# First layer's differential attention: the mix of weights and values as three split products, with one buffer of flipped weights

## The chip, the cores and the metric

The kernel runs on one core of one Trainium2 chip. The metric is the device time of one launch in microseconds. A core has five engines that run side by side, each through its own list of instructions in order: TensorE (PE, matmuls), VectorE (DVE), ScalarE (ACT), GpSimd (POOL) and SyncE (SP, which here only starts DMA transfers). They meet through semaphores alone. An engine that waits holds back everything behind the wait in its own list.

## The reference, cut to what matters

The program is a two-layer decoder block (differential attention, cross-attention, a gated feed-forward part, then dilated attention and the same two again) followed by a second block with a mixture of experts. The change lies in the first part, the differential attention of layer 0: 512 tokens, 8 heads, each with two score matrices (c = 0, 1) over 64 channels and 128 value channels.

```
s = jnp.einsum('bqhce,bkhce->bhcqk', q_blk, k) * (E ** -0.5)
s = s - slopes * dist
p = jax.nn.softmax(s, axis=-1)
attn = p[:, :, 0] - lam_full * p[:, :, 1]
return jnp.einsum('bhqk,bkhe->bqhe', attn, v)
...
o = rms_norm(o, subln) * (1.0 - lambda_init)
return o.reshape(B, S, D) @ w_o
```

Everything is float32. The change touches the last einsum, `attn` times `v`.

## The kernel before, in words

**Split products.** Most matmuls of the kernel work on pairs of tiles: a high part (the value rounded to the type `fp32r`, float32 at reduced precision) and a low part (what the rounding left). `triple` (L2444) sums three products: high x high, low x high, high x low. For a weight tile, ScalarE writes the high part (`high`, L882 and L883, two halves) and GpSimd the low part (`low`, L765 and L768). A unit is a weight slice of 1024 rows and 256 columns; there are two slots for units, so unit u + 2 is split after unit u has been used.

**The attention.** 32 items (8 heads h, 4 query blocks i, item n = 4h + i) pass through the engines as a pipeline written by hand: every engine has a function `diff_step(n)`, and step n holds work of several items. The projections of the next pairs of heads are made in the same steps, in quarters of a unit (`quarter`, L2494; 40 quarters, three for two steps, the last in step 25). A group of three units (role 0 queries, 1 keys, 2 values) serves two heads. After step 26 the quarters are gone and seven steps (27 to 32 and 35) have one slice of the first output projection each (`first_out`, six matmuls) as filler.

What is in step n on each engine, in this order:
- TensorE (L2609): in even steps the scores of items n and n + 1; the quarters; in steps 27 to 32 and 35 `first_out`; for n = 4h + 6 the product of head h (`diff_head`, stage 0, L2572), for n = 4h + 7 its mean of squares (L2577); then the flip of item n - 2: four 128x128 transposes of its weights `d_e` into the one bank `D_TURN` (`diff_flip`, L2556).
- ScalarE (L978): the two exponentials of item n (L947); for each finished half unit the store of the high part of queries or keys (`diff_store`, L938), and after the second half first the `high` of unit u + 2; the copy of the flipped weights of item n - 2 into `d_pt` (`diff_copy`, L955); three pieces of the norm of a head (steps 4h + 6, + 7, + 8).
- VectorE (L1691): the scores of item n, with bias and maximum (L1672), and the scaling of the maximum (L1676); the normalising and mixing of item n - 1 (L1682 to L1688); for each finished half unit the low part of queries or keys (L1636) or the copy of values (`diff_values`, L1660); in steps 4h + 8 and 4h + 9 the two pieces of the norm (L1705, L1709).
- GpSimd only makes the low parts of weight units, about 2.4 us for each half.

The product of a head is four float32 matmuls, 128x128 against 128x512 (`d_v` is stationary, `d_pt` moves). `d_pt` has two buffers, one for each parity of h. TensorE waits for `d_ptr` (the copies by ScalarE) before the product and before each flip, since a flip overwrites the bank that the copy reads. The finished head is normalised, split (`ah` by ScalarE, `al` by VectorE) and feeds the output projection; `al_ready` also holds back the product of the next head, which uses the same bank `D_OUT`.

Of the kernel before, what the change touches and what calls it, by code (L numbers as in the profile page):

```python
# [17 lines left out]
F32 = mybir.dt.float32  # L18
F32R = mybir.dt.float32r
I32 = mybir.dt.int32  # L20
ALU = mybir.AluOpType
# [3 lines left out]
P = 128  # L25
# [106 lines left out]
def program(nc, a, out):  # L132

    with ExitStack() as ctx:  # L134
        base = (nc.sbuf_base + 31) // 32 * 32

        def at(name, kb, shape, dt=F32):

            return nc.alloc_sbuf_tensor_at(name, shape, dt, offset=base + int(kb * 1024))
# [33 lines left out]
        d_k = at("d_k", A0 + 8, [P, 2, 2, T], F32R)  # L173
        d_ql = [at(f"d_ql{n}", kb, [P, T], F32R) for n, kb in enumerate((197.5, 199.5, 203.75, 205.75))]
        d_kl = [at(f"d_kl{n}", kb, [P, T], F32R) for n, kb in enumerate((201.5, 104, 110, 112))]
        d_v = at("d_v", A0 + 16, [P, 2, TT, UC])
        d_bias = at("d_bias", A0 + 24, [P, ZW])
        d_t = at("d_t", A0 + 27.5, [P, 2, 2, T])
        d_e = at("d_e", A0 + 35.5, [P, 3, T])
        d_e1 = at("d_e1", A0 + 41.5, [P, 3, T])  # L180
        d_o = at("d_o", A0 + 47.5, [P, T])
        d_sq = at("d_sq", A0 + 49.5, [P, T])
        d_pt = at("d_pt", 0, [P, 2, TT, T])

        l_q = at("l_q", A0, [P, 2, 3, T])
        l_k = at("l_k", A0 + 12, [P, 2, 3, T])
# [172 lines left out]
        b_sum = sem("b_sum")  # L359
        route_in, r_step, r_act, p_mm, p_step = (sem(n) for n in ("route_in", "r_step", "r_act", "p_mm", "p_step"))  # L360
        first_in, line_in = [wa_in, lbias_in, zc_out], route_in
        d_split, SPLITS_BEFORE = l_ah, 2 * DIFF_H
        l_split, COPIES_BEFORE = d_ptr, DIFF_H * TT
        e_in = [tables_in, p_in, lam_in, zc_out, wa_in, zs_out, lbias_in]
        spill_in = [sem("spill_in0"), sem("spill_in1")]
# [146 lines left out]
        def slot_of(u):  # L512
            assert u.step % 2 == 0
            return u.base % 2
# [358 lines left out]
        def _(act):  # L873
# [18 lines left out]
            def bank(j):  # L892
                return ps[:, j]

            def done(u, j):

                act.wait_ge(chunk_done, (u * 2 + (j + 1)).v)
# [37 lines left out]
            def diff_store(u, role, j):  # L935
                g = u.base // 3
                done(u, j)
                act.activation((d_q, d_k)[role][:, g % 2, j], bank(j), ACT.Copy,  # L938
                               scale=1.0 if role else 1 / DIFF_SLOPES[2 * g + j]).then_inc(d_split, 1)

# [9 lines left out]
            def diff_copy(n):  # L950
                h, i = n // TT, n % TT
                act.wait_ge(d_tr, n + 1)
                if i == 0 and h >= 2:
                    act.wait_ge(d_pv, h - 1)
                act.activation(d_pt[:, h % 2, :, i * P:(i + 1) * P],  # L955
                               ps[:, D_TURN].rearrange("p (k q) -> p k q", k=TT), ACT.Copy).then_inc(d_ptr, 1)

            def diff_head(h, stage):
# [19 lines left out]
            def diff_step(n):  # L978
                if n < DIFF_ITEMS:
                    diff_exp(n)  # L980
                    for u, role, q in diff_units(n):
                        if q == 1 and role < 2:
                            diff_store(u, role, 0)
                        if q == 3:
                            done(u, 1)
                            high(u + 2)
                            if role < 2:
                                diff_store(u, role, 1)
                if 2 <= n < DIFF_ITEMS + 2:
                    diff_copy(n - 2)  # L990
                for stage, after in enumerate((6, 7, 8)):
                    if n >= after and (n - after) % TT == 0:
                        diff_head((n - after) // TT, stage)
# [617 lines left out]
        def _(dve):  # L1611
            def bank(j):
                return ps[:, j]

            def done(u, j):
                dve.wait_ge(chunk_done, (u * 2 + (j + 1)).v)

            def own(sem_, value):

                dve.wait_ge(sem_, value.v if isinstance(value, Lin) else value)  # L1620
# [10 lines left out]
                              ).then_inc(second_lo, 1)  # L1631
            def diff_low(u, role, j):
                g = u.base // 3
                dve.wait_ge(d_split, 4 * g + 2 * role + j + 1)
                low, high_part = (d_ql, d_kl)[role][2 * (g % 2) + j], (d_q, d_k)[role][:, g % 2, j].bitcast(F32)
                dve.scalar_tensor_tensor(out=low[:], in0=bank(j), scalar=1.0 if role else 1 / DIFF_SLOPES[2 * g + j],  # L1636
                                         in1=high_part, op0=ALU.mult, op1=ALU.subtract).then_inc(drained[slot_of(u)], 1)
# [18 lines left out]


            def diff_values(u, j):
                done(u, j)
                dve.tensor_copy(d_v[:, u.base // 3 % 2, 2 * j:2 * j + 2, :], bank(j).rearrange("p (t n) -> p t n", t=2)  # L1660
                                ).then_inc(drained[slot_of(u)], 1)

            def diff_score(n):
                h, i, b = n // TT, n % TT, n % 2
                if n == 0:
                    dve.wait_ge(tables_in, 32)
                dve.wait_ge(d_qk, 2 * n + 2)
                if n >= 2:
                    dve.wait_ge(d_exp, 2 * n - 2)
                dve.memset(idle, 0.0)  # L1670
                for c, from_ in enumerate(score_banks(n)):
                    dve.tensor_tensor_reduce(d_t[:, b, c], ps[:, from_], d_bias[:, ZC - P * i:ZC - P * i + T],  # L1672
                                             1.0, TAKEN, ALU.add, ALU.max, accum_out=mx[:, b, c:c + 1]
                                             ).then_inc(d_scored, 1)
                own(d_scored, 2 * n + 2)
                dve.tensor_scalar(negm[:, b, 0:2], mx[:, b, 0:2], -0.125 * DIFF_SLOPES[h], None, ALU.mult  # L1676
                                  ).then_inc(d_negm, 1)

            def diff_mix(n):
# [8 lines left out]
                dve.scalar_tensor_tensor(out=d_e[:, e], in0=d_e1[:, e], scalar=rec[:, b, 1:2], in1=d_e[:, e],  # L1688
                                         op0=ALU.mult, op1=ALU.add).then_inc(d_mix, 1)

            def diff_step(n):  # L1691
                if n < DIFF_ITEMS:
                    diff_score(n)
                if 1 <= n <= DIFF_ITEMS:
                    diff_mix(n - 1)
                if n < DIFF_ITEMS:
                    for u, role, q in diff_units(n):
                        if role == 2 and q % 2:
                            diff_values(u, q // 2)
                        elif q % 2:  # L1700
                            diff_low(u, role, q // 2)
                if n >= 8 and (n - 8) % TT == 0:
                    h = (n - 8) // TT
                    dve.wait_ge(d_ln, 2 * h + 2)
                    dve.tensor_tensor(t2[:, 0], d_o[:], ps[:, D_OUT], ALU.mult).then_inc(d_on, 1)  # L1705
                if n >= 9 and (n - 9) % TT == 0:
                    h = (n - 9) // TT
                    dve.wait_ge(ah_ready, h + 1)
                    dve.tensor_tensor(al[:, h], ps[:, D_OUT], ah[:, h].bitcast(F32), ALU.subtract).then_inc(al_ready, 1)  # L1709
# [191 lines left out]
            def after_attention(layer):  # L1901
# [38 lines left out]
                def cross_scale(i):  # L1940
                    n = TT * layer + i
                    dve.wait_ge(x_exp, 4 * n + 4)
                    dve.reciprocal(rec[:, i % 2, 0:4], sums[:, i % 2, 0:4]).then_inc(x_rec, 1)
                    own(x_rec, n + 1)
                    for h in range(4):
                        dve.tensor_scalar(x_e[i][:, h * M:(h + 1) * M], x_e[i][:, h * M:(h + 1) * M],
                                          rec[:, i % 2, h:h + 1], None, ALU.mult).then_inc(x_mix, 1)
# [480 lines left out]
        def _(pe):  # L2428
# [15 lines left out]
            def triple(dst, stat_h, stat_l, mov_h, mov_l, first, last):  # L2444

                pe.matmul(dst, stat_h, mov_h, start=first, stop=False)  # L2446
                pe.matmul(dst, stat_l, mov_h, start=False, stop=False)  # L2447
                return pe.matmul(dst, stat_h, mov_l, start=False, stop=last)  # L2448
# [107 lines left out]
            def diff_flip(n):  # L2556
                pe.wait_ge(d_mix, n + 1)
                if n >= 1:
                    pe.wait_ge(d_ptr, n)
                for k in range(TT):  # L2560
                    tr = flip(ps[:, D_TURN, k * P:(k + 1) * P], d_e[:, n % 3, k * P:(k + 1) * P])
                tr.then_inc(d_tr, 1)

            def diff_head(h, stage):
                if stage == 0:
                    if h % 2 == 0:
                        emptied(pe, Lin(3 * (h // 2) + 2))
                    pe.wait_ge(d_ptr, 4 * h + 4)
                    if h >= 1:
                        pe.wait_ge(al_ready, h)  # L2570
                    for k in range(TT):
                        mm = pe.matmul(ps[:, D_OUT], d_v[:, h // 2 % 2, k, h % 2 * P:(h % 2 + 1) * P], d_pt[:, h % 2, k, :],  # L2572
                                       start=k == 0, stop=k == TT - 1)
                    mm.then_inc(d_pv, 1)
                else:
                    pe.wait_ge(d_osb, 2 * h + 2)
                    pe.matmul(ps[:, D_OUT], mean_p, d_sq[:], start=True, stop=True).then_inc(d_st, 1)  # L2577
# [677 lines left out]
```

## Time and profile before

| | us |
|---|---|
| median of 3 runs | 2596.34 (2595.29 to 2596.63) |
| the profiled execution | 2595.48 |
| its span, first to last instruction | 2593.7 |
| TensorE busy | 2547.4 (98%) |
| VectorE busy | 1092.5 (42%) |
| ScalarE busy | 1037.7 (40%) |
| GpSimd busy | 1022.1 (39%) |

The span is what lies between the first and the last instruction of the profiled execution. The granted clock of TensorE has a mean of 0.996 of full speed. The attention of layer 0 runs from about 35 to 240 us. Durations of matmuls in the timeline include the time in which a matmul leaves the array while the next has begun; the distance of two starts tells what one costs in a row of them.

### The profile page before, as it was taken

Reading aid. Unit: us, or ns where it says so; the run is one execution under the profiler, and the core shown is the slowest. Engines: PE = TensorE matmul, PEld = TensorE weight load, DVE = VectorE, ACT = ScalarE, POOL = GpSimd, SP = SyncE. Lnnn points to the kernel's source line nnn. Section 1 sums busy time; section 2 is a strip of 40 time slices with the busy share of each in tenths; the row PEclk is TensorE's granted clock in tenths of the full one; section 3 lists DMA queues with packets and bytes.
Section 4 is the critical chain, followed back from the end, with each engine's and each line's share of the span. In section 5 each row is a group of like instructions: output and inputs, shape, how many; then the busy total and the mean of one; then the engine's idle time right before and its main releaser. Section 6 shows DMA issues by size and latency. Waiting matters only on the chain. (4 is left out here: it accounts for less than half of the span.)

```text
span 2593.7 us, 36213 instructions
## 1 busy us (share of the span) xinstructions
PE 2547.4 (98%) x14144; PEld 2045.8 (79%) x14144; DVE 1092.5 (42%) x2244; ACT 1037.7 (40%) x1671; POOL 1022.1 (39%) x484
## 2 busy tenths in 40 slices
PE   9999999999999999999999999999999999999998
PEld 8776887888888888888887877888885887788555
DVE  5667325443225132322337346333145844524324
ACT  4555443423235243434444344323236335534222
POOL 3222543544445333322332424444442333544341
PEclk9999999999999999999999999999999999999999
DMA  5121322433333522222221312333322323225687
GB/s 168 66 66 51 129 98 68 119 98 97 98 89 115 171 82 66 66 71 77 66 81 66 114 61 75 96 94 97 98 85 66 127 72 103 64 74 207 253 325 299
DMA packets 300984, 279.80 MB, mean 108 GB/s; under 512 B 19102, under 2 KB 280623, under 8 KB 300452
## 3 DMA queue, kind: packets, MB, share of 16 engines
q1 hardware_dynamic: 292036, 270.03, 32.5%
q0 software_dynamic: 8784, 7.68, 0.9%
q8 instruction: 104, 1.70, 0.3%
q14 instruction: 44, 0.36, 0.0%
q10 hardware_dynamic: 16, 0.03, 0.0%
HBM read 302.50 MB, written 24.67 MB: 126 GB/s over the span
## 5 line engine op out<-in xcount | busy, mean ns | idle before, releaser
L765 POOL TENSOR_TENSOR wl<-raw,wh 128x1024 fp32r<-128x1024 f32 (+1 forms) x189 | 447.2, 2366 | 1392.8 <-ACT wh L882 1369.8
L2446 PE MATMUL ps<-xh,wh 128*128 128x512 f32 x1672 | 666.0, 398 | 9.5 <-POOL wl L768 3.2
L2448 PE MATMUL ps<-xl,wh 128*128 128x512 f32 x1672 | 653.1, 391 | 0.0
L2447 PE MATMUL ps<-xh,wl 128*128 128x512 f32 x1672 | 652.1, 390 | 0.0
L768 POOL TENSOR_TENSOR wl<-raw,wh 128x1024 fp32r<-128x1024 f32 (+1 forms) x189 | 477.7, 2527 | 0.0
L882 ACT ACTIVATE wh<-raw 128x1024 fp32r<-128x1024 f32 (+1 forms) x186 | 193.3, 1039 | 512.2 <-PE ps L2448 506.3
L2446 PEld LDWEIGHTS ps<-xh,wh 128*128 128x128 f32 x1672 | 314.4, 188 | 88.3 <-issue 15.0
L2448 PEld LDWEIGHTS ps<-xl,wh 128*128 128x128 f32 x1672 | 314.3, 188 | 67.6
L2447 PEld LDWEIGHTS ps<-xh,wl 128*128 128x128 f32 x1672 | 314.6, 188 | 61.5 <-issue 0.2
L2446 PE MATMUL ps<-ah,wh 128*128 128x512 f32 x608 | 240.6, 396 | 4.3 <-DVE X L1811 2.9
L2448 PE MATMUL ps<-al,wh 128*128 128x512 f32 x608 | 236.8, 390 | 0.0
L2447 PE MATMUL ps<-ah,wl 128*128 128x512 f32 x608 | 236.7, 389 | 0.0
L2446 PE MATMUL ps<-wh,xh 128*128 128x256 f32 x672 | 196.5, 292 | 0.0
L2447 PE MATMUL ps<-wh,xl 128*128 128x256 f32 x672 | 192.0, 286 | 0.0
L2448 PE MATMUL ps<-wl,xh 128*128 128x256 f32 x672 | 192.0, 286 | 0.0
L883 ACT ACTIVATE wh<-raw 128x1024 fp32r<-128x1024 f32 (+1 forms) x186 | 190.7, 1025 | 0.0
L2446 PEld LDWEIGHTS ps<-ah,wh 128*128 128x128 f32 x608 | 114.1, 188 | 36.0 <-issue 9.4
L2446 PEld LDWEIGHTS ps<-wh,xh 128*128 128x128 f32 x672 | 130.9, 195 | 5.7 <-issue 4.7
L2448 PEld LDWEIGHTS ps<-al,wh 128*128 128x128 f32 x608 | 114.1, 188 | 24.1
L2447 PEld LDWEIGHTS ps<-ah,wl 128*128 128x128 f32 x608 | 114.2, 188 | 23.8 <-issue 1.0
L2447 PEld LDWEIGHTS ps<-wh,xl 128*128 128x128 f32 x672 | 131.0, 195 | 0.6 <-issue 0.5
L2448 PEld LDWEIGHTS ps<-wl,xh 128*128 128x128 f32 x672 | 130.8, 195 | 0.0
(427 smaller groups left out, 3570.3 us busy)
## 6 DMA issues: line engine op xcount, KB each, us to landing
raw<-in_ffn_w_in SPq DMA_DIRECT2D x88, 512.0 KB, 5.0
e_w<-in_w_experts SPq DMA_DIRECT2D x29, 1536.0 KB, 11.3
raw<-in_dil_w_qkv SPq DMA_DIRECT2D x72, 512.0 KB, 4.5
raw<-in_w_in SPq DMA_DIRECT2D x42, 512.0 KB, 4.7
raw<-in_xatt_w_kv SPq DMA_DIRECT2D x32, 512.0 KB, 4.4
raw<-in_ffn_w_out SPq DMA_DIRECT2D x32, 512.0 KB, 4.1
raw<-in_diff_w_qkv SPq DMA_DIRECT2D x22, 512.0 KB, 4.7
raw<-in_xatt_w_q SPq DMA_DIRECT2D x16, 512.0 KB, 4.5
```

What stands on the lines that cost most here:

```text
L765: pool.tensor_tensor(wl[:, s, 0:4, 0:n], raw[:, s, 0:4, 0:n], wh[:, s, 0:4, 0:n].bitcast(F32), ALU.subtract)
L768: pool.tensor_tensor(wl[:, s, 4:8, 0:n], raw[:, s, 4:8, 0:n], wh[:, s, 4:8, 0:n].bitcast(F32), ALU.subtract).then_inc(lo_done, 1)
L882: act.activation(wh[:, s, 0:4, 0:n], raw[:, s, 0:4, 0:n], ACT.Copy).then_inc(hi_done, 1)
L883: act.activation(wh[:, s, 4:8, 0:n], raw[:, s, 4:8, 0:n], ACT.Copy).then_inc(hi_done, 1)
L2446: pe.matmul(dst, stat_h, mov_h, start=first, stop=False)
L2447: pe.matmul(dst, stat_l, mov_h, start=False, stop=False)
L2448: return pe.matmul(dst, stat_h, mov_l, start=False, stop=last)
```

## The change

The product of a head becomes three split products for each of the four key blocks. Four parts belong to it:
- values: ScalarE stores their high part (`d_v`, now `fp32r`) through `diff_store` with role 2, VectorE then subtracts it from the bank to get the low part (`d_vl`, which lies in chunks 6 and 7 of `ah` and `al`, not in use then). VectorE's copy of the values goes.
- weights: ScalarE's copy writes `d_pt` as `fp32r`; VectorE gets a new instruction for each item, `diff_weights` (the flipped weights in the bank minus the high part, into `d_pl`). It stands in step n + 3 for item n, between the scores of item n + 3 and the mixing of item n + 2.
- `d_pt` has one buffer in place of two; the copy of a head's first item waits for the product of the head before.
- TensorE waits for `d_plow` (the low parts by VectorE) where it waited for `d_ptr`.

```diff
-        d_v = at("d_v", A0 + 16, [P, 2, TT, UC])
+        d_v = at("d_v", A0 + 16, [P, 2, TT, UC], F32R)
+        d_vl = [[x[:, 6 + n].rearrange("p (t n) -> p t n", t=2) for x in (ah, al)] for n in range(2)]
-        d_pt = at("d_pt", 0, [P, 2, TT, T])
+        d_pt, d_pl = (at(name, kb, [P, TT, T], F32R) for name, kb in (("d_pt", 0), ("d_pl", 8)))
...
             def diff_store(u, role, j):
                 g = u.base // 3
                 done(u, j)
+                if role == 2:
+                    act.activation(d_v[:, g % 2, 2 * j:2 * j + 2, :], bank(j).rearrange("p (t n) -> p t n", t=2), ACT.Copy
+                                   ).then_inc(d_split, 1)
+                    return
...
-                if i == 0 and h >= 2:
-                    act.wait_ge(d_pv, h - 1)
-                act.activation(d_pt[:, h % 2, :, i * P:(i + 1) * P],
+                if i == 0 and h >= 1:
+                    act.wait_ge(d_pv, h)
+                act.activation(d_pt[:, :, i * P:(i + 1) * P],
...
-                        if q == 1 and role < 2:
+                        if q == 1:
                             diff_store(u, role, 0)
                         if q == 3:
                             done(u, 1)
                             high(u + 2)
-                            if role < 2:
-                                diff_store(u, role, 1)
+                            diff_store(u, role, 1)
...
             def diff_values(u, j):
-                done(u, j)
-                dve.tensor_copy(d_v[:, u.base // 3 % 2, 2 * j:2 * j + 2, :], bank(j).rearrange("p (t n) -> p t n", t=2)
-                                ).then_inc(drained[slot_of(u)], 1)
+                g = u.base // 3
+                dve.wait_ge(d_split, 6 * g + 4 + j + 1)
+                dve.tensor_tensor(d_vl[g % 2][j], bank(j).rearrange("p (t n) -> p t n", t=2),
+                                  d_v[:, g % 2, 2 * j:2 * j + 2, :].bitcast(F32), ALU.subtract
+                                  ).then_inc(drained[slot_of(u)], 1)
...
+            def diff_weights(n):
+                i = n % TT
+                dve.wait_ge(d_ptr, n + 1)
+                part = slice(i * P, (i + 1) * P)
+                dve.tensor_tensor(d_pl[:, :, part], ps[:, D_TURN].rearrange("p (k q) -> p k q", k=TT),
+                                  d_pt[:, :, part].bitcast(F32), ALU.subtract).then_inc(d_plow, 1)
+
             def diff_step(n):
                 if n < DIFF_ITEMS:
                     diff_score(n)
+                if 3 <= n < DIFF_ITEMS + 3:
+                    diff_weights(n - 3)
                 if 1 <= n <= DIFF_ITEMS:
                     diff_mix(n - 1)
...
             def diff_flip(n):
                 pe.wait_ge(d_mix, n + 1)
                 if n >= 1:
-                    pe.wait_ge(d_ptr, n)
+                    pe.wait_ge(d_plow, n)
...
-                    pe.wait_ge(d_ptr, 4 * h + 4)
+                    pe.wait_ge(d_plow, 4 * h + 4)
...
-                        mm = pe.matmul(ps[:, D_OUT], d_v[:, h // 2 % 2, k, h % 2 * P:(h % 2 + 1) * P], d_pt[:, h % 2, k, :],
-                                       start=k == 0, stop=k == TT - 1)
+                        cols = slice(h % 2 * P, (h % 2 + 1) * P)
+                        mm = triple(ps[:, D_OUT], d_v[:, h // 2 % 2, k, cols], d_vl[h // 2 % 2][k // 2][:, k % 2, cols],
+                                    d_pt[:, k, :], d_pl[:, k, :], k == 0, k == TT - 1)
```

The rest of the diff renumbers semaphores that are used again later (`l_ah`, `x_rec`).

## Rows read from the trace of the kernel before

**Rows 1.** Page, busy time (share of the span) and instructions of each engine.
```profile
PE 2547.4 (98%) x14144; PEld 2045.8 (79%) x14144; DVE 1092.5 (42%) x2244; ACT 1037.7 (40%) x1671; POOL 1022.1 (39%) x484
```
**Rows 2.** Windows: stretch, length, busy us of PE PEld DVE ACT POOL, clock, DMA.
```profile
127.00:180.00 53.00, 53.00 (x294) 41.04 (x293) 34.12 (x90) 31.59 (x63) 14.26 (x6) 1.00 0.19 61
205.00:233.00 28.00, 24.63 (x112) 15.54 (x110) 18.91 (x59) 18.81 (x40) 0.00 (x0) 1.00 0.11 38
```
**Rows 3.** Timeline of TensorE around one head's product: start us, us, engine, line, operation.
```profile
100.14 0.39 PE L2447 MATMUL ps<-xh,wl 128*128 128x512 f32 x1
100.36 0.39 PE L2448 MATMUL ps<-xl,wh 128*128 128x512 f32 x1
100.59 3.59 PE L2572 MATMUL ps<-d_pt,d_v 128*128 128x512 f32 x8
104.02 0.60 PE L2442 MATMUL ps<-const,d_e 128*128 128x128 f32 x4
```
**Rows 4.** Groups of instructions by line and shape, 0 to 520 us: busy us, mean ns.
```profile
L1688 DVE SCALAR_TENSOR_TENSOR d_e<-d_e,small,d_e 128x512 f32<-128x512 f32 x32 | 24.1, 752 | 3.4
L1792 DVE TENSOR_TENSOR X<-xh,xl 128x512 f32<-128x512 f32 x16 | 17.5, 1136 | 0.0
L1709 DVE TENSOR_TENSOR al<-ps,ah 128x512 fp32r<-128x512 f32 x8 | 5.5, 684 | 2.8 <-ACT ah L976 2.8
L955 ACT ACTIVATE d_pt<-ps 128x512 f32<-128x512 f32 x32 | 19.0, 593 | 31.6 <-PE ps L2442 31.6
```
**Rows 5.** Instructions at tile `d_e`, one line: durations in ns, min/median/max.
```profile
L1685 DVE TENSOR_SCALAR d_e<-d_e,small x32: 476/478/2392, 41.7 to 225.0; 128x512 f32<-128x512 f32 x32
```
**Rows 6.** Timeline, steps 1 to 3, four engines.
```profile
45.14 0.69 DVE L1660 COPY d_v<-ps 128x512 f32<-128x512 f32 x1 [2.04 <-PE ps L2448]
46.19 1.04 ACT L883 ACTIVATE wh<-raw 128x1024 fp32r<-128x1024 f32 x1
48.73 2.39 POOL L768 TENSOR_TENSOR wl<-raw,wh 128x1024 fp32r<-128x1024 f32 x1
55.08 0.16 DVE L1682 RECIPROCAL small<-small 128x2 f32<-128x2 f32 x1
55.42 0.60 PE L2442 MATMUL ps<-const,d_e 128*128 128x128 f32 x4
```
**Rows 7.** Timeline, step 13, three engines.
```profile
116.46 0.68 DVE L1705 TENSOR_TENSOR t<-d_o,ps 128x512 f32<-128x512 f32 x1
116.83 2.40 POOL L768 TENSOR_TENSOR wl<-raw,wh 128x1024 fp32r<-128x1024 f32 x1
118.41 0.85 DVE L1676 TENSOR_SCALAR small<-small 128x2 f32<-128x2 f32 x1
118.98 0.60 PE L2442 MATMUL ps<-const,d_e 128*128 128x128 f32 x4
119.17 0.15 DVE L1682 RECIPROCAL small<-small 128x2 f32<-128x2 f32 x1
```
**Rows 8.** Timeline, steps 25 and 26, four engines.
```profile
198.42 0.69 DVE L1660 COPY d_v<-ps 128x512 f32<-128x512 f32 x1 [1.91 <-PE ps L2448]
199.61 1.04 ACT L883 ACTIVATE wh<-raw 128x1024 fp32r<-128x1024 f32 x1
201.18 3.70 PE L2572 MATMUL ps<-d_pt,d_v 128*128 128x512 f32 x8 [0.79 <-ACT d_pt L955]
202.10 2.36 POOL L768 TENSOR_TENSOR wl<-raw,wh 128x1024 fp32r<-128x1024 f32 x1
```
**Rows 9.** Timeline, steps 30 to 34, VectorE and TensorE.
```profile
216.72 0.69 DVE L1672 CUSTOM_DVE_ANT_0 d_t<-ps,d_bias 128x512 f32<-128x512 f32 x1
219.72 0.69 DVE L1672 CUSTOM_DVE_ANT_0 d_t<-ps,d_bias 128x512 f32<-128x512 f32 x1
227.43 0.63 PE L2442 MATMUL ps<-const,d_e 128*128 128x128 f32 x4 [0.78 <-ACT d_pt L955]
229.61 3.67 PE L2572 MATMUL ps<-d_pt,d_v 128*128 128x512 f32 x8 [1.56 <-DVE al L1709]
```

More of the change, by code:

```diff
@@ L361, in program @@
         first_in, line_in = [wa_in, lbias_in, zc_out], route_in
-        d_split, SPLITS_BEFORE = l_ah, 2 * DIFF_H
+        d_split, SPLITS_BEFORE = l_ah, 3 * DIFF_H
+        d_plow, P_LOWS = x_rec, DIFF_H * TT
         l_split, COPIES_BEFORE = d_ptr, DIFF_H * TT
@@ L1633, in diff_low @@
                 g = u.base // 3
-                dve.wait_ge(d_split, 4 * g + 2 * role + j + 1)
+                dve.wait_ge(d_split, 6 * g + 2 * role + j + 1)
                 low, high_part = (d_ql, d_kl)[role][2 * (g % 2) + j], (d_q, d_k)[role][:, g % 2, j].bitcast(F32)
@@ L1943, in cross_scale @@
                     dve.reciprocal(rec[:, i % 2, 0:4], sums[:, i % 2, 0:4]).then_inc(x_rec, 1)
-                    own(x_rec, n + 1)
+                    own(x_rec, P_LOWS + n + 1)
                     for h in range(4):
```

## The prediction

> **What bounds the kernel now.** I read the busy shares of the page first: TensorE is busy for 98% of the span, no other engine for half of it [rows 1]. So a microsecond of matmul taken away should be a microsecond gained, unless TensorE then waits. The windows say where it would: from 127 to 180 us TensorE has no gap at all (53.00 of 53.00), with VectorE at 34.12; from 205 to 233 us, where the quarters are gone and only `first_out` is left as filler, TensorE stands still for 3.37 us of 28 and VectorE is busy for 18.91 of them [rows 2]. The page and the windows can't tell a gap of 0 that has 5 us to spare from one that has none, and the change moves waits. So I went through the timelines of all engines from 35 to 245 us, step by step, and noted for each flip and each product when TensorE came to it and when VectorE had passed the place where the new instruction stands.
>
> **The product on TensorE.** A head's product is eight records (two for a float32 matmul) from 100.59 to the flip at 104.02: 3.43 us. A split product of the same size costs the distance of two starts, 100.36 to 100.59, 0.23 us (0.2275 over ten of them) [rows 3]. Twelve of them: 2.73 us. Gain 0.70 us a head, 5.6 us for eight. What bounds this one: no less than 0.2275 each; a float32 record's 0.43 would be dearer than now (12 x 0.43 = 5.2 us), but the nearest rows have the same shape and type, so I take 0.23.
>
> The Trainium skill ("FP8 and Floating Point Precision", TensorE Precision Notes) says that true float32 takes four passes through the array; three in place of four would be 2.57 us, a gain of 0.86 us a head in place of 0.70. The rows have 3.43 us, 0.21 for each of 16 passes, and 0.23 for a split product, so the gain is less than a quarter. The skill also has ("TensorE: Matmul & The Clock Gate", Back-to-back issue gap) about 131 ns for each matmul of 512 columns in a sustained stream; 12 of them would be 1.57 us, and the sum below would come out 9.3 us lower, at 2593. This trace has 0.23 us in its longest streams, so it does not agree, and I give that no chance.
>
> **The copy of values that becomes a store and a subtraction.** VectorE's copy (0.69 us) and the subtraction (as L1709, 0.68 us [rows 4]) cost the same. ScalarE gets eight stores of about 0.59 us, and it has room (31.59 of 53 busy [rows 2]). What counts is place: the second half's store stands behind `high` of unit u + 2, two halves of about 1 us. VectorE, in order, waits there. In step 1 the copy stood at 45.14, `high` ends at 47.2 [rows 6], so the subtraction starts at 47.8: 2.6 us later. The same holds in steps 9, 17 and 25 (198.42, `high` to 200.6 [rows 8]).
>
> **The new subtraction, `diff_weights`, 32 times.** One operand in PSUM and one in SBUF, 512 elements: 0.68 us, next start 0.61 later, as L1709; bounds from 0.48 (L1685, one input, its median [rows 5]) to 1.14 (L1792, both inputs in SBUF), with 0.75 for L1688 between [rows 4]. While GpSimd runs, VectorE's scalings of SBUF tiles stop until GpSimd's instruction ends (L1676 takes 0.85 us in place of 0.17, up to 119.2, where L768 ends), but L1705, with one PSUM operand, keeps its 0.68 under the same L768 [rows 7]. So I take 0.68, not blocked.
>
> What matters is the order. `flip(n)`, TensorE's step n + 2, now needs `diff_weights(n - 1)`, VectorE's step n + 2, which stands behind the scores of item n + 2 and their L1676. Before, it needed only the copy one step back. In the periods of eight steps:
> - Step 3: by the late subtraction in step 1, scores of item 2 shift from 46.07 to 48.4; their L1676 then falls under L768 and waits until 51.1 [rows 6]. Item 3's scores end at 55.3, `diff_weights(0)` at 56.0; with 0.1 us for the semaphore `flip(1)` starts at 56.1 where it stood at 55.42: +0.7.
> - Step 13: `flip(11)` starts at 118.98, when VectorE is still behind L1676 until 119.17, the start of the next instruction. 119.17 + 0.69 + 0.14 = 120.0: +1.0 [rows 7]. The pattern is the same in steps 5 (flip at 66.33, VectorE free at 66.51) and 21 (171.64, 171.82): 3 x 1.0 us.
> - Steps 7 and 15: the need (133.55) and the flip, earlier by the gain (134.28 - 0.70), fall together: 0, with nothing to spare. Steps 10 and 18: the product at 100.59 needs `diff_weights(7)`, ready at 100.0 after the late values: 0, with 0.6 to spare. In the others 2 us and more are free.
>
> Up to the product of head 4 (step 22): four products -2.8, stalls 0.7 + 3 x 1.0 = +3.7, sum +0.9 us. TensorE has no gap to give them back to.
>
> **The tail, steps 22 to 35.** From here I went through the queues, each instruction starting when its engine and its semaphores allow, with the durations above. The clock below is that of the trace before, from the product of head 4 on.
> - Product of head 4: -0.70, so step 26 begins early. The last quarter is done at 197.7; ScalarE: exponentials to 198.0, `high` to 199.9, store of values to 200.5. VectorE: low part of values 200.55, `al` 201.15, scores of item 26 201.75 to 203.0, L1676 blocked by L768 until 203.8, `diff_weights(23)` to 204.45. The product of head 5 starts at 204.6, where it stood at 201.18 [rows 8]. TensorE has only the scores before it, done at 199.7: a hole of 4.9 us. This is the largest single term, +3.4 against the old clock.
> - `flip(24)` at 207.35 (-0.70 by the shorter product), `flip(25)` 210.6, `flip(26)` 214.35.
> - Items 27 to 31: a step of scores and mixing costs VectorE 3.0 us (216.72 to 219.72 [rows 9]), now 3.6, and 4.2 with a piece of the norm, while TensorE's filler of a step is 1.5 us. `diff_weights(26)` ends at 218.4 (norm piece L1705 and scores of item 29 ahead of it): `flip(27)` at 218.5, before 213.39. Product of head 6 at 222.7 (217.56), `flip(28)` 225.4 (220.99), `flip(29)` 228.7 (224.22), `flip(30)` 230.7 (226.05).
> - The end is a chain without filler: L1705 in step 32 waits behind `diff_weights(29)` and the mixing of item 31, to 232.75; `diff_weights(30)` to 233.35; `flip(31)` 233.5 (227.43); ScalarE's copy of item 31 behind the norm, to 234.75; VectorE `al`, then `diff_weights(31)` to 235.5; product of head 7 at 235.6 (229.61) [rows 9]: +6.0. It is 0.70 shorter: +5.3 at its end. The norm of head 7 and the rest of the projection follow with it.
>
> The other edits cost nothing: the single `d_pt` buffer makes ScalarE wait for the product of head h - 1 in front of the copy of item 4h, but TensorE does that product ahead of the flip that the copy waits for anyway; if it were not so it would show as ScalarE waiting for L2572. No DMA moves; TensorE's bank 0 or 1 is asked for again 5 us or more after the late subtraction of values.
>
> **Sum.** +0.9 + 5.3 = +6.2 us on the profiled execution, 2595.48 us (span 2593.7 and 1.8 around it): 2601.7. That execution is 0.86 below the median, so 2602.5 for the median. After the attention TensorE is bound by its own work again, so nothing gives the 6 us back.
>
> **The rivals.**
> 1. Only the cost on TensorE counts: the waits are hidden, gain 5.6 us, 2590.7. For it: 98% busy, no gap in most of the stretch, VectorE with 19 of 53 us free. Against it: in step 13 VectorE is behind L1676 when the flip comes. It needs an error in my reading of the order.
> 2. The holes in the first 22 steps don't come (VectorE finishes earlier than I place it, by 1 us), only the tail: 6.2 - 3.7 = +2.5, 2598.8.
> 3. The new subtraction is dearer: it runs as two SBUF inputs do (1.14) or is stopped by GpSimd. About twelve of them stand in front of a TensorE that waits (four stalls, eight steps of the tail): 12 x 0.45 = 5.4 us on top, 2607.9. For it: `d_pt` and `d_pl` are written in four pieces of 128, which no row has. Against it: the row of L1705 under L768. At the low bound, 0.48, the twelve give -2.4 us.
>
> On the side other than my forecast is rival 1; it decides if the waits cost less than 5.6 us minus the 5.2 that can be told apart.
>
> **The numbers.** About 0.2%, 5.2 us, is what a measurement can tell from no change: slower from 2601.5, faster below 2591.2. Forecast 0.55 (0.41 of it above 2601.5, 0.14 below); rival 1 0.10 (0.09 below 2591.2, 0.01 above); rival 2 0.17 (same); rival 3 0.18 (slower). Slower 0.59, same 0.32, faster 0.09. The range reaches from a bit below rival 2 to rival 3: 2597.5 to 2608.
>
> **What would show it.** After the change: records of L2572's split products with starts 0.23 apart and 2.7 us for a head; TensorE waiting for VectorE's new line before `flip` in steps 3, 5, 13 and 21 for 0.7 to 1.0 us; the largest hole, near 5 us, before the product of head 5 with VectorE's new line as its end; some 7 us of further holes from there to the product of head 7, the longest before `flip(27)` and `flip(31)`; the new line at 0.68 us. Wrong: no wait in step 13; the hole at head 5 under 2 us; a start distance other than 0.23; a wait of ScalarE for the product.

## The result, and the profile after

| | median us | lowest to highest | runs |
|---|---|---|---|
| before | 2595.99 | 2593.84 to 2596.63 | 6 |
| changed | 2606.83 | 2604.06 to 2610.49 | 6 |

The ratio is 1.0044, 95% interval 1.0031 to 1.0057: slower by 8 to 15 us. The forecast was 2602.5, range 2597.5 to 2608: the direction and the mechanism hold, the size came out at 10.8 us where 6.2 had been worked out. Most of the missing 4.6 us is a term that the sum did not have: TensorE's clock.

The profiled execution of the changed kernel is the fastest of its six (2604.06 us). Its page has the same busy time of TensorE as before [rows 1], 11 us more of VectorE, and a span 8.6 us longer:
```profile
span 2602.3 us, 36318 instructions
PE 2547.7 (98%) x14176; PEld 2052.9 (79%) x14176; DVE 1103.7 (42%) x2276; ACT 1041.1 (40%) x1679; POOL 1022.7 (39%) x484
```
"The same busy time" is already odd: the product should have saved 5.6 us. The windows (columns as in [rows 2]) say why. The stretch 127 to 180 now has a gap of 0.86 us, and in the tail the column behind POOL, the granted clock, is no longer 1.00:
```profile
127.00:180.00 53.00, 52.14 (x304) 42.68 (x303) 36.82 (x98) 32.16 (x64) 14.32 (x6) 1.00 0.19 61
205.00:233.00 28.00, 24.79 (x109) 17.63 (x110) 20.42 (x62) 16.28 (x38) 0.00 (x0) 0.88 0.12 39
```
The waits of TensorE between 0 and 260 us (who waited for whom: total us, times, longest) are led by the new VectorE line; before the change no wait of TensorE there was longer than the 1.56 us of [rows 9]:
```profile
PE ps L2458 <- DVE d_pl L1702: 7.4, 6, 2.2
PE ps L2462 <- DVE d_pl L1702: 6.1, 2, 4.7
PE ps L2594 <- ACT d_sq L972: 0.5, 2, 0.3
```
L2458 is the flip, L2462 the first of a split product, L1702 `diff_weights`. Its 32 instructions take what was assumed, 0.68 us:
```profile
L1702 DVE TENSOR_TENSOR d_pl<-ps,d_pt x32: 676/683/693, 55.0 to 238.1; 128x512 fp32r<-128x512 f32 x32
```

**Step 13** (timeline; answers to [rows 7]). GpSimd's L770 ends at 119.4, with it VectorE's scaling L1683; then comes the subtraction, then the flip. The flip before it stood 0.16 us later than in the kernel before, this one 1.17, so the step costs 1.0 us:
```profile
116.99 2.40 POOL L770 TENSOR_TENSOR wl<-raw,wh 128x1024 fp32r<-128x1024 f32 x1
118.57 0.85 DVE L1683 TENSOR_SCALAR small<-small 128x2 f32<-128x2 f32 x1
119.33 0.68 DVE L1702 TENSOR_TENSOR d_pl<-ps,d_pt 128x512 fp32r<-128x512 f32 x1
120.16 0.63 PE L2458 MATMUL ps<-const,d_e 128*128 128x128 f32 x4 [0.85 <-DVE d_pl L1702]
```

**Steps 25 and 26** (timeline; answers to [rows 8]). Read it as a chain: ScalarE's `high` (L885) to 201.0, the store of values (L941), VectorE's low part of them (L1666), the piece of the norm (L1725), scores, the scaling L1683 held until L770 ends at 204.8, `diff_weights(23)`, the product:
```profile
199.94 1.04 ACT L885 ACTIVATE wh<-raw 128x1024 fp32r<-128x1024 f32 x1
200.89 0.58 ACT L941 ACTIVATE d_v<-ps 128x512 fp32r<-128x512 f32 x1
201.50 0.69 DVE L1666 TENSOR_TENSOR al<-ps,d_v 128x512 fp32r<-128x512 f32 x1 [2.73 <-ACT d_v L941]
202.10 0.68 DVE L1725 TENSOR_TENSOR al<-ps,ah 128x512 fp32r<-128x512 f32 x1
202.42 2.36 POOL L770 TENSOR_TENSOR wl<-raw,wh 128x1024 fp32r<-128x1024 f32 x1
204.05 0.75 DVE L1683 TENSOR_SCALAR small<-small 128x2 f32<-128x2 f32 x1
204.72 0.68 DVE L1702 TENSOR_TENSOR d_pl<-ps,d_pt 128x512 fp32r<-128x512 f32 x1
205.45 0.79 PE L2462 MATMUL ps<-d_pt,d_v 128*128 128x512 f32 x1 [4.71 <-DVE d_pl L1702]
206.04 0.63 PE L2463 MATMUL ps<-d_pt,ah 128*128 128x512 f32 x1
206.47 0.63 PE L2464 MATMUL ps<-d_pl,d_v 128*128 128x512 f32 x1
208.93 0.40 PE L2462 MATMUL ps<-d_pt,d_v 128*128 128x512 f32 x1
209.16 0.39 PE L2463 MATMUL ps<-d_pt,al 128*128 128x512 f32 x1
```
The last five rows are the surprise. The product starts where it was forecast (204.6, once the 0.94 us by which head 4 already stood later are taken off 205.45). But its starts are 0.43 apart at first and 0.23 only from about 208.5 on. That is the clock: windows of 5 us have
```profile
200.00:205.00 5.00, 0.74 (x8) 0.25 (x4) 3.47 (x9) 2.11 (x5) 4.67 (x2) 0.99 0.00 0
205.00:210.00 5.00, 4.55 (x17) 3.66 (x17) 3.23 (x11) 1.36 (x4) 0.00 (x0) 0.67 0.63 210
220.00:225.00 5.00, 4.14 (x19) 2.85 (x20) 4.80 (x15) 2.69 (x8) 0.00 (x0) 0.69 0.00 2
240.00:245.00 5.00, 5.00 (x18) 3.82 (x17) 0.00 (x0) 1.09 (x2) 0.00 (x0) 0.76 0.00 0
```
Each comes with or behind a wait for L1702; in the 5 us before each, TensorE was busy for 0.74, 3.64 and 1.73 us. A start distance of 0.43 in place of 0.23 is the lower of the clock's two levels, 1.2 in place of 2.4 GHz; 0.67 is a mean over both. In the attention busy time stays the same (210.8 us from 35 to 250 before, 210.9 from 35 to 260.2 after): what the slow matmuls took longer, some 4 us, ate most of the product's 5.6.

**Where the loss is made.** The last matmuls of the attention (the first of `first_out` behind head 7 and the next) stand 10.2 us later than before, and this shift stays the same up to 2000 us. Behind that the clock is low for a while in both executions, in the same stages but not for the same time (mean of 2010 to 2030 us: 0.83 before, 0.94 after; 2100 to 2120: 0.91 and 0.83; 2130 to 2160: 0.89 and 0.94). The shift goes to 8.6, 10.1 and back to 8.6 us there, and that is the difference of the two spans. No line of the change touches these stages. So the 10.2 us in the attention are the number to explain.

### The profile page after: what moved, and what is told of

Its sections match the earlier page's. It is cut to its first block and busy times, and to the rows that moved or that the text cites. A ratio compares the mean times of both kernels' runs of the same rounds, so it can differ in the third digit from the quotient of the medians.

```text
span 2602.3 us, 36318 instructions
## 1 busy us (share of the span) xinstructions
PE 2547.7 (98%) x14176; PEld 2052.9 (79%) x14176; DVE 1103.7 (42%) x2276; ACT 1041.1 (40%) x1679; POOL 1022.7 (39%) x484
## 5 line engine op out<-in xcount | busy, mean ns | idle before, releaser
L2462 PE MATMUL ps<-xh,wh 128*128 128x512 f32 x1672 | 666.6, 399 | 9.1 <-POOL wl L770 2.3
L770 POOL TENSOR_TENSOR wl<-raw,wh 128x1024 fp32r<-128x1024 f32 (+1 forms) x189 | 477.8, 2528 | 0.0
L2462 PEld LDWEIGHTS ps<-xh,wh 128*128 128x128 f32 x1672 | 314.6, 188 | 88.0 <-issue 14.4
L2462 PE MATMUL ps<-ah,wh 128*128 128x512 f32 x608 | 240.5, 396 | 4.3 <-DVE X L1827 2.9
L2462 PE MATMUL ps<-wh,xh 128*128 128x256 f32 x672 | 195.5, 291 | 0.0
L885 ACT ACTIVATE wh<-raw 128x1024 fp32r<-128x1024 f32 (+1 forms) x186 | 190.6, 1025 | 0.0
L2462 PEld LDWEIGHTS ps<-ah,wh 128*128 128x128 f32 x608 | 114.3, 188 | 36.2 <-issue 9.4
L2462 PEld LDWEIGHTS ps<-wh,xh 128*128 128x128 f32 x672 | 129.8, 193 | 5.3 <-issue 4.3
```

The lines of the kernel that those rows point to most:

```text
L770: pool.tensor_tensor(wl[:, s, 4:8, 0:n], raw[:, s, 4:8, 0:n], wh[:, s, 4:8, 0:n].bitcast(F32), ALU.subtract).then_inc(lo_done, 1)
L885: act.activation(wh[:, s, 4:8, 0:n], raw[:, s, 4:8, 0:n], ACT.Copy).then_inc(hi_done, 1)
```

## The experiments

Each was timed against the kernel before on the same chip. Differences between kernels of one group are the safest; medians of the kernel before were 2596.49 (beside e1, e3, e4, e5), 2595.73 (beside e2, e6, e7, e8) and 2596.66 (beside e9, e10, e12).

| | median us | lowest to highest | ratio to before, 95% |
|---|---|---|---|
| e4_nolow | 2591.65 | 2589.26 to 2593.43 | 0.9974 to 0.9992 |
| e5_f32 | 2612.3 | 2610.66 to 2614.16 | 1.0052 to 1.008 |
| e3_store | 2605.16 | 2602.34 to 2605.66 | 1.0022 to 1.005 |
| e1_warm | 2628.86 | 2626.98 to 2629.03 | 1.0109 to 1.014 |
| e8_again | 2608.67 | 2605.68 to 2609.89 | 1.0031 to 1.0058 |
| e7_fill | 2602.08 | 2601.55 to 2603.04 | 1.0015 to 1.0034 |
| e2_first | 2601.94 | 2601.09 to 2603.56 | 1.0015 to 1.0034 |
| e6_both | 2601.31 | 2600.03 to 2602.22 | 1.0011 to 1.0029 |
| e9_half | 2592.35 | 2591.89 to 2594.2 | 0.9977 to 0.9995 |
| e10_half_late | 2596.27 | 2594.66 to 2597.53 | 0.999 to 1.0008 |
| e12_both_fill | 2597.01 | 2595.59 to 2598.4 | 0.9994 to 1.0012 |

### e4_nolow: the products without the new subtraction

```diff
-                if 3 <= n < DIFF_ITEMS + 3:
-                    diff_weights(n - 3)
...
-                    pe.wait_ge(d_plow, n)
+                    pe.wait_ge(d_ptr, n)
...
-                                    d_pt[:, k, :], d_pl[:, k, :], k == 0, k == TT - 1)
+                                    d_pt[:, k, :], d_pt[:, k, :], k == 0, k == TT - 1)
```


> The changed kernel without VectorE's subtraction for the weights, and with TensorE waiting for ScalarE's copy as before the change; the third product takes the high part again, so TensorE does as much as in the changed kernel. It leaves the low part of the weights out of the mix. Theory (the split products gain 0.70 us a head, the whole loss is the new instruction and its wait): no wait in steps 3, 5, 13 and 21, no fall of the clock between 200 and 245 us, and a gain over the kernel before of 4 to 5.6 us, 2590.5 to 2592. Rival (the products gain little, or the late values alone cost several microseconds): 2595 or more.

Measured: 2591.65, 4.8 us below the kernel before. The waits of TensorE from 35 to 250 us:
```profile
PE ps L2460 <- DVE al L1723: 3.8, 2, 2.2
PE ps L2456 <- ACT d_pt L961: 0.8, 1, 0.8
```
No wait before step 26; the 2.2 us are there. One point of the theory fails: the clock does fall after the two waits for `al` (0.69 from 200 to 205), so the late values alone can cause that. The gain of the product is real, and the new instruction with its wait is what turns it into a loss.

### e5_f32: all waits, but the float32 product

```diff
-                        mm = triple(ps[:, D_OUT], d_v[:, h // 2 % 2, k, cols], d_vl[h // 2 % 2][k // 2][:, k % 2, cols],
-                                    d_pt[:, k, :], d_pl[:, k, :], k == 0, k == TT - 1)
+                        mm = pe.matmul(ps[:, D_OUT], d_v[:, h // 2 % 2, k, cols].bitcast(F32),
+                                       d_pt[:, k, :].bitcast(F32), start=k == 0, stop=k == TT - 1)
```


> The changed kernel with everything that it stores, subtracts and waits for, but the product as four float32 matmuls on the high parts (the low parts are made and not used, so they are left out of the mix). Theory (the product's 0.70 us a head is really gained in the changed kernel, under all the waits): 4 to 5.6 us slower than the changed kernel, 2611 to 2612.5. Rival (in the changed kernel the shorter product only lengthens the wait behind it, so nothing of the 5.6 us is gained): within 1.5 us of 2606.8.

Measured: 2612.3, 5.5 us above the changed kernel's first runs (3.6 above e8_again, which ran in another group). The waits for the new line are those of the changed kernel, to the tenth:
```profile
PE ps L2458 <- DVE d_pl L1702: 7.4, 6, 2.2
PE ps L2589 <- DVE d_pl L1702: 6.1, 2, 4.7
```
A shorter product does not lengthen the wait behind it. The rival falls; the 3.6 us against e8_again are a little under the 4 expected.

### e1_warm and e7_fill: the holes filled

Both put dummy matmuls into four holes; e7_fill in its own words:
```diff
+            WARM_A, WARM_B, WARM_C, WARM_D = 20, 9, 9, 5
+            def fill_hole(bank, count):
+                for _ in range(count):
+                    pe.matmul(ps[:, bank, 0:P], ones[:], ones[:], start=True, stop=True)
...
+                if n == 27:
+                    pe.wait_ge(d_scored, 58)
+                    fill_hole(4, WARM_B)
+                if n == 31:
+                    pe.wait_ge(d_scored, 2 * DIFF_ITEMS)
+                    fill_hole(4, WARM_C)
                 pe.wait_ge(d_mix, n + 1)
...
+                    if h == 5:
+                        emptied(pe, Lin(3 * (h // 2) + 3))
+                        fill_hole(0, WARM_A)
+                    if h == 7:
+                        pe.wait_ge(d_scored, 2 * DIFF_ITEMS)
+                        fill_hole(5, WARM_D)
                     pe.wait_ge(d_plow, 4 * h + 4)
```


> The changed kernel, with dummy matmuls of ones in the four longest holes of TensorE in the tail: 20 before the product of head 5, 9 before the flip of item 27, 9 before the flip of item 31, 5 before the product of head 7. The waits stay as they are. Theory (a part of the loss is the clock: after the holes the granted clock falls and the next 3 us of matmuls run at half speed, 1.4 + 1.2 + 1.7 us by the trace of the changed kernel): the clock stays at 1.00 between 205 and 250 us, starts are 0.23 apart right after each hole, the holes end where they did, and the time falls by about 4 us, from 2606.8 to 2602.5. Its spread between runs shrinks too. Rival (only the waits cost; what the slow matmuls lose is hidden by the next wait): within 1 us of 2606.8.

Measured: 2628.86. The clock did stay at 1.00 from 200 to 262 us, but the time says nothing of what that is worth: my helper `keep_warm` was shadowed by one of the kernel's own, with 512 columns, and 20 of its matmuls (two records each) took 17.43 us:
```profile
200.55 17.43 PE L2795 MATMUL ps<-const 128*128 128x512 f32 x40
```


> What e1_warm was meant to be: there a helper of the same name further down took the place of mine, and its matmuls of 512 columns made the first hole 17 us long. Now the changed kernel with dummy matmuls of 128 columns, about 0.21 us each: 20 before the product of head 5, 9 before the flip of item 27, 9 before the flip of item 31, 5 before the product of head 7. The waits stay. Theory (the fall of the clock after the holes costs 1.4 + 1.2 + 1.7 us): the granted clock stays at 1.00 from 200 to 250 us, starts are 0.23 apart behind each hole, the holes end where they did, and the time is 3 to 4.5 us below that of the changed kernel run beside it. Rival (what the slow matmuls lose is hidden by the next wait): within 1 us of it.

Measured: 2602.08, 6.6 us below e8_again beside it and 4.8 below the changed kernel's first runs. The windows of 205 to 210 and 220 to 225 us:
```profile
205.00:210.00 5.00, 4.90 (x30) 4.07 (x28) 4.01 (x12) 1.79 (x5) 0.56 (x1) 1.00 0.63 206
220.00:225.00 5.00, 4.49 (x26) 3.03 (x25) 4.79 (x16) 2.80 (x8) 0.00 (x0) 1.00 0.01 2
```
The first fill ends 0.1 us before the product of head 5, and that product starts no later than without it (25.2 us behind the product of head 4 in both):
```profile
201.40 4.73 PE L2576 MATMUL ps<-ones 128*128 128x128 f32 x40
206.23 0.50 PE L2462 MATMUL ps<-d_pt,d_v 128*128 128x512 f32 x1
```
The clock stays, and the kernel that still waits everywhere is at the 2602.5 that the prediction had without a clock term. The gain over e8_again is more than the 3 to 4.5 us expected; that was worked out from the trace of the changed kernel's fastest run. The spread shrinks from 4.2 us (e8_again) to 1.5.

### e8_again: the changed kernel once more

> The changed kernel, unchanged, beside the others on the same chip. Both theories: 2604 to 2610 us, as in its first runs, about 10 us over the kernel before.

Measured: 2608.67. Its profile shows the same waits for L1702, but the clock fell otherwise: longer behind the first and the third hole (compare 0.67 and 0.76 above), and not at all behind the second (220 to 225: 1.00, where it was 0.69):
```profile
205.00:210.00 5.00, 3.90 (x9) 3.13 (x10) 3.88 (x12) 1.52 (x4) 0.42 (x1) 0.50 0.61 210
240.00:245.00 5.00, 5.00 (x13) 3.84 (x13) 0.00 (x0) 0.00 (x0) 0.00 (x0) 0.50 0.00 0
```
These two falls cost 2.3 and 2.6 us. The span is 4.7 us longer than the one profiled first (2607.0 against 2602.3). Of these, 0.7 had arisen ahead of head 4 and 0.9 in the tail; 1.6 came at 390 us, where the clock fell in this execution alone (390 to 395: 0.69 against 1.00), and the rest behind 2000 us. So the falls in the tail are only a part of the spread.

### e3_store: the values stored ahead of the weights

```diff
-                            done(u, 1)
-                            high(u + 2)
-                            diff_store(u, role, 1)
+                            if role == 2:
+                                diff_store(u, role, 1)
+                            done(u, 1)
+                            high(u + 2)
+                            if role < 2:
+                                diff_store(u, role, 1)
```


> The changed kernel, with ScalarE's store of the second half of values ahead of the high part of the next unit's weights, where it stood behind. Theory (the late values set the hole before the product of head 5, and the wait in step 3): VectorE's subtraction of values in step 25 starts 2 us earlier, the product of head 5 starts about 1.9 us earlier than in the changed kernel and the hole is 2.8 us in place of 4.7; the flip of item 1 no longer waits; with a smaller fall of the clock the time is 2 to 4 us lower, 2603 to 2605. Rival (the new subtraction of weights alone makes that hole, the values fit beside it): the hole stays at 4 us or more and the time within 1 us of 2606.8.

Measured: 2605.16, 1.7 below the changed kernel's first runs; the two intervals overlap, so the times do not show a gain, the trace does. The hole before the product of head 5 is 2.9 us in place of 4.7, close to the 2.8 worked out:
```profile
PE ps L2461 <- DVE d_pl L1705: 7.2, 6, 2.2
PE ps L2465 <- DVE d_pl L1705: 4.3, 2, 2.9
```
The flips still wait six times (the first for 0.3 us in place of 0.5), so "the flip of item 1 no longer waits" was wrong.

### e2_first and e6_both: the subtraction first in its step

```diff
+                if 3 <= n < DIFF_ITEMS + 3:
+                    diff_weights(n - 3)
                 if n < DIFF_ITEMS:
                     diff_score(n)
-                if 3 <= n < DIFF_ITEMS + 3:
-                    diff_weights(n - 3)
```


> The changed kernel, with VectorE's subtraction of weights at the start of its step, ahead of the scores of the step, where it stood behind them. The same instructions and waits. Theory (the loss is where the subtraction stands in VectorE's queue, behind the scores and their scaling, not its 0.7 us): no wait of TensorE in steps 3, 5, 13 and 21 (3.7 us), the product of head 5 starts 2 us earlier, the flips of items 27 to 31 earlier by a step's scores, 1.3 us; the time is 6 to 9 us below the changed kernel, 2598 to 2601. Rival (VectorE is simply full in the tail, the order only moves the wait from the flips to the scores): no more than the 3.7 us of the early steps, 2603 or more.

Measured: 2601.94, 6.7 below e8_again. The flips' waits fall from six to three, all in the tail:
```profile
PE ps L2462 <- DVE d_pl L1702: 5.2, 2, 3.8
PE ps L2458 <- DVE d_pl L1702: 4.9, 3, 2.1
```
So the four early waits (3.7 us) were a matter of place alone; the tail was only partly so (the hole before head 5 went from 4.7 to 3.8 us). The waits before the flip of item 31 (2.1) and the product of head 7 (1.4) do not care where in the step the subtraction stands: there are no scores there to be behind.

In this order L1702 also runs under GpSimd, nine times, and takes 680 to 693 ns there:
```profile
115.53 2.41 POOL L770 TENSOR_TENSOR wl<-raw,wh 128x1024 fp32r<-128x1024 f32 x1
115.75 0.69 DVE L1702 TENSOR_TENSOR d_pl<-ps,d_pt 128x512 fp32r<-128x512 f32 x1
```

> The order of e2_first and ScalarE's store of the values ahead of the high part of weights, together. Theory (two separate causes: place of the subtraction, late values): the hole before the product of head 5 is under 1.5 us, the clock doesn't fall there, and the time is 1.5 to 3 us below e2_first, at or just above the kernel before, 2595 to 2599. Rival (the values cost nothing once the subtraction stands first): as e2_first.

Measured: 2601.31, 0.6 below e2_first, which the runs alone can't tell from nothing. It fits the trace: the hole before head 5 is still 3.1 us, 0.7 shorter than in e2_first, and the clock falls as it does there (0.66 from 200 to 205 us in both):
```profile
199.70 0.50 PE L2465 MATMUL ps<-d_pt,d_v 128*128 128x512 f32 x1 [3.09 <-DVE d_pl L1705]
198.96 0.69 DVE L1705 TENSOR_TENSOR d_pl<-ps,d_pt 128x512 fp32r<-128x512 f32 x1 [1.08 <-ACT d_pt L961]
```
My expectation (under 1.5 us) missed that with the subtraction first its own input is late: ScalarE's copy of item 23 stands behind `high`. One queue's order was mended, the next one's showed.

### e12_both_fill: order and clock together

The edits of e6_both and the fills of e7_fill, with 13, 7, 9 and 5 matmuls.

> e6_both with dummy matmuls of 128 columns in its holes (13 before the product of head 5, 7 before the flip of item 27, 9 before the flip of item 31, 5 before the product of head 7). Theory (two terms that add: the waits, and the clock that falls after them): the clock stays at 1.00, and the time is 3 to 4 us below e6_both, 2597.5 to 2598.5, still 2 us above the kernel before, which is what the waits of the tail cost beyond the product's gain. Rival: as e6_both, 2601.

Measured: 2597.01, 4.3 below e6_both (5.2 if each is taken against the kernel before in its own group) and level with the kernel before (0.9994 to 1.0012). The two terms add, and the clock is 1.00 throughout the tail. The 2 us that the waits should still leave don't stand out in the medians (interval -1.6 to +3.1 us), but in the trace they do: the matmuls behind the attention stand 1.7 us later than in the kernel before, and the two spans come out nearly equal (2593.9 and 2593.7) only by the stages behind 2100 us.

### e9_half and e10_half_late: only where quarters cover it

Heads 0 to 3 by split products, heads 4 to 7 as before the change. The core of the edit:
```diff
-                if 3 <= n < DIFF_ITEMS + 3:
+                if 3 <= n < 16 + 3:
...
-                    pe.wait_ge(d_plow, n)
+                    pe.wait_ge(d_plow if n <= 16 else d_ptr, n)
...
+                        if h >= 4:
+                            mm = pe.matmul(ps[:, D_OUT], d_vf[:, h // 2 % 2, k, cols], d_ptf[:, h % 2, k, :],
+                                           start=k == 0, stop=k == TT - 1)
+                            continue
```


> Heads 0 to 3 as in e6_both (split products, VectorE's subtraction of weights first in its step, the store of values ahead of the weights), heads 4 to 7 as in the kernel before (float32 product, two buffers, VectorE's copy of values, TensorE waits for ScalarE's copy). Theory (the product gains 0.70 us a head where quarters cover the chain, and the loss is all in the tail): no new wait of TensorE, no fall of the clock between 200 and 245 us, 4 x 0.70 = 2.8 us below the kernel before. Rival (the subtraction costs TensorE something also where quarters cover it): the kernel before or slower.

Measured: 2592.35 against 2596.66, ratio 0.9977 to 0.9995: faster than both kernels. That is 4.3 us where 2.8 were forecast, and the interval (1.3 to 6.0 us) holds both. In the trace the product of head 4 starts 3.16 us earlier than in the kernel before, 2.9 of them gained since the first flip. The waits of TensorE are those of the kernel before:
```profile
PE ps L2602 <- DVE al L1737: 1.6, 1, 1.6
PE ps L2602 <- ACT d_ptf L965: 0.8, 1, 0.8
```
"No fall of the clock" was wrong: the mean of 205 to 245 us is 0.96. The float32 product of head 7 runs into it and takes 1.7 us longer, so the attention ends only 1.5 us earlier; the rest of the profiled gain (3.5 us) lies behind 1980 us:
```profile
226.45 5.37 PE L2602 MATMUL ps<-d_ptf,d_vf 128*128 128x512 f32 x8 [1.56 <-DVE al L1737]
```

> As e9_half, but with the subtraction of weights behind the scores of its step and the store of values behind the weights' high part, as in the changed kernel. Theory: the waits of the early steps come back, 0.5 us in step 3 and 0.9 to 1.0 us in steps 5 and 13, 2.4 us in all, so it stands 2 to 2.7 us above e9_half and within 1 us of the kernel before. Rival (these waits are hidden later): as e9_half.

Measured: 2596.27, 3.9 above e9_half (more than the 2 to 2.7 expected), level with the kernel before. Three waits are back; and in this execution the clock stays at 1.00 in the tail, behind the same two waits of 0.8 and 1.6 us that e9_half has:
```profile
PE ps L2467 <- DVE d_pl L1711: 2.2, 3, 0.9
PE ps L2599 <- DVE al L1734: 1.6, 1, 1.6
```
The wait row counts 2.2 us where the starts of the flips shift by 2.7 (0.7 + 1.0 + 1.0): a wait's row begins at the end of the last matmul's row, and that row (0.39 us) reaches 0.16 beyond the 0.23 that the matmul costs in a stream.

## Why the prediction was right, and where it was wrong

**The product:** right. Starts are 0.23 apart, 2.73 us from 75.47 to the flip at 78.20, 0.70 less than 3.43. e4_nolow and e5_f32 show the gain from both sides, 4.8 and 3.6 to 5.5 us.

**The early steps:** right to a tenth. Against the kernel before, the flips of items 1, 3, 11 and 19 fall back by 0.67, 1.00, 1.01 and 1.01 us more than the flips ahead of them (forecast 0.7 and three times 1.0), each product takes 0.70 back, and the product of head 4 starts at 180.27 where it stood at 179.33: +0.94, forecast +0.9. That the total agrees so well is in part luck: the two executions were already 0.29 us apart, the other way, at the flip of item 0, and from there to head 4 it is +1.23 (+1.18 in e8_again, +1.17 in e7_fill); the 0.3 us more are small shifts of under 0.1 us that the sum did not have. Steps 7, 10, 15 and 18 don't wait. What made these numbers come out was to place the new instruction in VectorE's queue for each step of the period and not to look at its busy share.

**The hole before head 5:** right. Forecast start 204.6 on the old clock, measured 205.45 - 0.94 = 204.5; hole 4.9, measured 4.7.

**The tail:** the waits were right, the end was not. Subtract 0.94 from the starts of the changed kernel and compare with the forecast: the flip of item 24 comes 1.3 us later than forecast, those of 25, 26 and 27 1.3 to 1.4, the product of head 6 and the flips of 28 to 31 2.3 to 2.4, the product of head 7 2.35, the matmuls behind it 4.0. Between the steps of this staircase nothing is lost; each step is one fall of the clock, 1.3 + 1.0 + 1.7 us. e7_fill, where the clock stays, confirms the waits by themselves: with the 1.69 us taken off by which its head 4 is late, the product of head 5 starts at 204.5 (forecast 204.6), the flip of item 27 at 218.6 (218.5), the products of heads 6 and 7 at 222.8 (222.7) and 235.8 (235.6), and the attention ends 5.5 us behind the kernel before (5.3).

**The step that failed** is the sentence "TensorE has only the scores before it, done at 199.7: a hole of 4.9 us", together with the sum, which priced that hole and those after it by their length alone. The work behind a hole was costed at 0.23 us a matmul, and some 3 us of it ran at 0.43. Sum: 0.9 + 5.3 + 4.0 = 10.2 us, which is the shift measured in the attention. e7_fill takes the term out and lands at 2602.08, against 2602.5.

**Rivals.** 1 (only TensorE's cost counts) is what e4_nolow does, and only because it takes the wait away. 2 (no early waits) and 3 (a dearer subtraction) are refuted by the rows of steps 3, 5, 13, 21 and by 676 to 693 ns for all 32. In the changed kernel L1702 never stands beside GpSimd for more than 0.06 us, so that GpSimd doesn't hold it is shown by e2_first (nine times, 680 to 693 ns). The single `d_pt` buffer made nobody wait: no wait of ScalarE's copy ends with a product. Of the "some 7 us of further holes" in the tail the rows show 6.4, 0.5 of them before means of squares, where the kernel before waits too.

**Still open:** why the clock falls behind some of these waits and not behind others. In e9_half it falls behind waits of 0.8 and 1.6 us, in e10_half_late and in the kernel before the same two waits leave it at 1.00; the changed kernel itself loses it behind the 2.2 us before the flip of item 27 in one execution and not in the other. e6_both gains so little over e2_first because its shallower hole (3.1 us) is followed by the same fall.

## What to carry to other kernels

A cheap instruction on an engine that is half idle is priced by its place: list, for each step of the period, what stands ahead of it in its queue and who waits behind its semaphore, and look at stages without filler by themselves (here the same edit gains 0.70 us a head with the projections beside it, once the subtraction stands first in its step, and loses in the tail). Price a hole in TensorE by its length and by what the clock does to the work behind it; here that was 4.0 of 10.2 us. When an exchange pays in one stage and costs in the next, make it only in the first (e9_half, the one version that leaves nothing out of the mix and beats the kernel before).

## What the runs showed of the hardware that I had not expected

- With holes of 4.7, 2.2 and 2.1 + 1.4 us the clock fell in the changed kernel, and matmuls of 512 columns started 0.43 apart for 2.7 to 3.5 us: from the first one on behind the first and the last hole, from 1.2 us behind the end of the second. In the kernel before, with waits of up to 1.56 us in the same stretch, the granted clock was 1.00 in every window of 5 us from 225 to 250; e9_half, with the same two waits, lost it.
- How long it stays low differs from run to run (mean of 205 to 210 us: 0.67 and 0.50 in two executions of the same kernel). The mean clock over the whole run goes with the time: of the changed kernel's first six runs the three at 0.994 took 2604.1 to 2606.1 us and the three at 0.993 took 2607.5 to 2610.5. With the holes filled it is 0.995 or 0.996 in all ten, and the spread 1.5 us in place of 6.4.
- The first `fp32r` matmul behind the float32 mean of squares has 0.63 us to the next start (245.23 to 245.86), in place of 0.23. That is not its cost: it starts 0.54 us after the float32 matmul, which costs 0.86 elsewhere. Both together take 1.17 us, 0.08 more than 0.86 and 0.23.
